# Norm sums four at a time in column strips, projections by pairs of blocks with token tiles outside, pointwise bias off TensorE

## What was changed

Norm sums of all tiles but the last of norm 4: four squares are summed by four matmuls into the four 32-partition strips of one bank (`tile_position`), with 32 columns of the constant matrix. At the end of a tile ScalarE copies the bank to RSTD ("npart"), and one fp32 matmul with SEL adds the four strips ("ncomb") ahead of the root. `proj_rest` walks blocks in pairs with the token tile outside. The ring slots of `wo` go 0 to 3 in turn, with loads released ahead of "aend". The bias matmuls of pw2 go; the squares and the scaling of norm 1 add G1B = gate x bias instead, and GpSimd adds it to X during the first FFN.

```diff
-            out += [(("wo", b), (0, 1, 2, 0, 1, 2, 3, 0)[b]) for b in range(8)]
-            turn = 1
+            out += [(("wo", b), b % 4) for b in range(8)]
+            turn = 0
...
-    pend, nsq = [], [0]
-    left = {}
-    last_sum = {}
+    pend, nsq, calls = {}, [0], [0]
+    taken, done4, freed_by = {}, {}, {}
 
     def norm_sq(nm, c, t, key):
-        add(("sq", nsq[0], NORM_LAY[nm], c, t, key))
-        pend.append((nm, t, nsq[0]))
+        g = nsq[0]
         nsq[0] += 1
-
-    def norm_flush(keep):
-        while len(pend) > keep:
-            nm, t, g = pend.pop(0)
-            k = left.get((nm, t), KC)
-            add(("ss", g, nm, t, k == KC, k == 1))
-            left[(nm, t)] = k - 1
-            last_sum[(nm, t)] = g
+        add(("sq", g, nm, c, t, key, freed_by.get(g - NSQ)))
+        assert g < NSQ or g - NSQ in freed_by
+        pend.setdefault((nm, t), []).append((g, calls[0]))
+
+    def norm_flush(lag):
+
+        calls[0] += 1
+        for (nm, t), waiting in pend.items():
+            if (nm, t) == (4, 2):
+                while waiting and calls[0] - waiting[0][1] >= lag:
+                    g = waiting.pop(0)[0]
+                    k = taken.get((nm, t), 0)
+                    add(("ss", (g,), nm, t, k == 0, k == KC - 1))
+                    taken[(nm, t)], done4[(nm, t)], freed_by[g] = k + 1, g, ("ss", g)
+                continue
+            while len(waiting) >= 4 and calls[0] - waiting[3][1] >= lag:
+                four = tuple(waiting.pop(0)[0] for _ in range(4))
+                k = taken.get((nm, t), 0)
+                add(("ss", four, nm, t, k == 0, k == KC - 4))
+                taken[(nm, t)], done4[(nm, t)] = k + 4, four[3]
+                freed_by.update(dict.fromkeys(four, ("ss", four[3])))
+
+    def norm_part(nm, t):
+        assert taken[(nm, t)] == KC
+        if (nm, t) != (4, 2):
+            add(("npart", nm, t, done4[(nm, t)]))
 
     def norm_finish(nm, t):
-        assert left[(nm, t)] == 0
-        add(("nfin", nm, t, last_sum[(nm, t)]))
+        if (nm, t) != (4, 2):
+            add(("ncomb", nm, t))
+        add(("nfin", nm, t, done4[(nm, t)]))
...
+        norm_part(nm, 2)
+        yield
         norm_finish(nm, 2)
...
-        add(("hbias", t, wide))
-        norm_flush(0)
...
-    def proj_rest(wname, li, lay, nm, bl, xkey, bias):
-        items = [(b, h, t) for b in bl[:-2] for h in range(2) for t in range(3)]
-        items += [(b, h, t) for t in range(3) for b in bl[-2:] for h in range(2)]
-        late, gen, done = [], None, set()
-        key = None
+    def proj_rest(wname, li, lay, nm, bl, xkey):
+        items = [(b, h, t) for p in range(0, len(bl), 2) for t in range(3) for b in bl[p:p + 2] for h in range(2)]
+        late, gen, key, parted, done = [], None, None, [], set()
         for x, (b, h, t) in enumerate(items):
             n = 2 * b + h
             key = ("grp", wname, n, t)
-            add(("grp", wname, n, t, x % 4, bias))
+            add(("grp", wname, n, t, x % 4))
             if not any(it[0] == b for it in items[x + 1:]):
                 release((wname, b), key)
-            if li == 0 and (b, h, t) in ((4, 1, 2), (5, 1, 2)):
-                mod(0, 36 + b, 7)
-            norm_flush(0)
+            if li == 0 and x in (1, 4):
+                mod(0, 40 + x // 4, 7)
+            norm_flush(1)
             add(("resid", li, lay, n, t, x % 4, key, xkey(n, t)))
             late.append((n, t))
             while len(late) > (0 if x + 1 == len(items) else 1):
...
                 norm_sq(nm, m, mt, ("res", li, m, mt))
             if gen is not None:
                 pump(gen, 5)
+            if parted:
+                pt_ = parted.pop(0)
+                if gen is not None:
+                    pump(gen, 40)
+                norm_finish(nm, pt_)
+                gen = norm_apply(nm, pt_, key)
             for tt_ in range(3):
-                if left.get((nm, tt_), KC) == 0 and tt_ not in done:
-                    if gen is not None:
-                        pump(gen, 40)
+                if taken.get((nm, tt_), 0) == KC and tt_ not in done:
                     done.add(tt_)
-                    norm_finish(nm, tt_)
-                    gen = norm_apply(nm, tt_, key)
+                    norm_part(nm, tt_)
+                    parted.append(tt_)
+        assert not parted and len(done) == 2
         pump(gen, 40)
         return last_tile(nm, key)
 
-    gen_in = proj_rest("pw2", 0, 0, 1, [4, 5, 6, 7], lambda n, t: ("xr", t, n // 4), True)
+    gen_in = proj_rest("pw2", 0, 0, 1, [4, 5, 6, 7], lambda n, t: ("xr", t, n // 4))
...
-        gu(0, 0, 0, 1)
+        gu(0, 0, 1, 1)
...
+                if li == 0 and it[1] < 6:
+                    for c in range(4 * it[1] - 8, 4 * it[1] - 4):
+                        add(("xbias", 0, c))
...
-                    if t > 0 and b == 0 and h == 2:
+                    if t > 0 and n == 1:
+                        norm_part(nm, t - 1)
+                    if t > 0 and n == 2:
                         norm_finish(nm, t - 1)
...
+    advance()
     add(("aend",))
...
-                        mm(PS[HEADB[n]][:, 0:TN[t]], w[:, k, 128 * (n % 2):128 * (n % 2) + 128], hv(k, 0, t), k == 0, False)
-                elif kind == "hbias":
-                    t, wide = a
-                    pe.wait_ge(*at("brow"))
-                    for n in range(wide):
-                        i = mm(PS[HEADB[n]][:, 0:TN[t]], BROW[0:33, 128 * n:128 * n + 128], ONER[0:33, 0:TN[t]], False, True)
-                    i.then_inc(*on(("hb", t)))
+                        i = mm(PS[HEADB[n]][:, 0:TN[t]], w[:, k, 128 * (n % 2):128 * (n % 2) + 128], hv(k, 0, t), k == 0, k == KC - 1)
+                    if k == KC - 1:
+                        i.then_inc(*on(("hb", t)))
                 elif kind == "ss":
-                    g, nm, t, first, last = a
+                    four, nm, t, first, last = a
                     bi, n = NORM_BANKS[nm][t], CN[NORM_LAY[nm]][t]
                     if first:
                         claim(bi)
-                    pe.wait_ge(*at("sq", g))
-                    mm(PS[bi][:, 0:n], ONESB[:], SQ[g % NSQ][:, 0:n], first, last).then_inc(*on(("ss", g)))
+                    for x, g in enumerate(four):
+                        pe.wait_ge(*at("sq", four[-1]))
+                        if len(four) == 1:
+                            i = mm(PS[bi][:, 0:n], ONESB[:], SQ[g % NSQ][:, 0:n], first, last)
+                        else:
+                            i = mm(PS[bi][32 * x:32 * x + 32, 0:n], ONESB[:, 0:32], SQ[g % NSQ][:, 0:n], first, last,
+                                   tile_position=(0, 32 * x))
+                    i.then_inc(*on(("ss", four[-1])))
+                elif kind == "ncomb":
+                    nm, t = a
+                    bi, n = NORM_BANKS[nm][t], CN[NORM_LAY[nm]][t]
+                    pe.wait_ge(*at("npart", nm, t))
+                    mm(PS[bi][:, 0:n], SEL[:], RSTD[:, t % 2, 0:n], True, True).then_inc(*on(("ncomb", nm, t)))
                 elif kind == "grp":
-                    wname, n, t, bi, bias = a
+                    wname, n, t, bi = a
                     pe.wait_ge(*at("w", wname, n // 2))
                     w, m = block((wname, n // 2)), 128 * (n % 2)
                     claim(bi)
                     if wname == "pw2":
                         for k in range(KC):
-                            mm(PS[bi][:, 0:TN[t]], w[:, k, m:m + 128], hv(k, 0, t), k == 0, False)
-                        i = mm(PS[bi][:, 0:TN[t]], BROW[0:33, 128 * n:128 * n + 128], ONER[0:33, 0:TN[t]], False, True)
+                            i = mm(PS[bi][:, 0:TN[t]], w[:, k, m:m + 128], hv(k, 0, t), k == 0, k == KC - 1)
...
-                    g, lay, c, t, key = a
+                    g, nm, c, t, key, free = a
+                    lay = NORM_LAY[nm]
                     q.wait_ge(*at(*key))
-                    if g >= NSQ:
-                        q.wait_ge(*at("ss", g - NSQ))
-                    act(cv3(SQ[g % NSQ][:, 0:CN[lay][t]], lay, t), xv(c, lay, t), AF.Square).then_inc(*on(("sq", g)))
+                    if free:
+                        q.wait_ge(*at(*free))
+                    if nm == 1:
+                        i = act(SQ[g % NSQ][:, 0:384], xv(c, 0, t, True), AF.Square, bias=G1B[:, c, 0:1])
+                        if t == 2:
+                            for s in range(2):
+                                i = act(SQ[g % NSQ][:, 384 + 16 * s:400 + 16 * s], X[:, c, 1152 + 16 * s:1168 + 16 * s], AF.Square,
+                                        bias=G1B[:, c, 1 + s:2 + s])
+                    else:
+                        i = act(cv3(SQ[g % NSQ][:, 0:CN[lay][t]], lay, t), xv(c, lay, t), AF.Square)
+                    i.then_inc(*on(("sq", g)))
                 elif kind == "nfin":
+                    nm, t, g = a
+                    n, bi = CN[NORM_LAY[nm]][t], NORM_BANKS[nm][t]
+                    if (nm, t) != (4, 2):
```

(85 more changed lines are left out.)

## The computation

```python
def conv_module(h, state, w_pw1, b_pw1, w_dw, b_dw, ln_g, ln_b, w_pw2, b_pw2):
...
    z = jax.nn.silu(layer_norm(z, ln_g, ln_b))
    return z @ w_pw2 + b_pw2, up[:, T:]
...
    for i in range(DEPTH):
        mod = jax.nn.silu(c) @ p['w_mod'][i] + p['b_mod'][i]
        sh1, sc1, g1, sh2, sc2, g2 = jnp.split(mod, 6, axis=-1)
        h = modulate(rms_norm(x, p['norm_mix'][i]), sh1, sc1)
...
        x = x + g1[:, None, :] * y
        h = modulate(rms_norm(x, p['norm_ffn'][i]), sh2, sc2)
        x = x + g2[:, None, :] * swiglu(h, p['w_gu'][i], p['w_down'][i])
    return rms_norm(x, p['norm_out']), jnp.stack(new_conv), jnp.stack(new_k), jnp.stack(new_v)
```

## Baseline

| | before |
|---|---|
| time, median of 3 (lowest to highest) | 3377.22 us (3233.38 to 3575.98) |
| the profiled execution: time, span | 3233.23 us, 3232.2 us |
| spans of the 8 cores in it | 3214.7 to 3232.2 us |
| granted TensorE clock, by core | 0.970 to 0.973 |
| TensorE busy | 3002.0 us (93%) |
| VectorE, ScalarE, GpSimd busy | 1178.7, 673.8, 266.0 us |
| chain that ended last, TensorE's share | 85% |
| TensorE idle before ACT-made SCR tiles | 81.0 us in 26 waits, the longest 30.6 |

### One profiled run, no edit

How to read it: one execution, slowest core, us unless ns; L and a number is a source line. 1 busy time by engine, 2 the same in 40 slices (tenths; PEclk the granted TensorE clock), 3 DMA queues, 4 the chain that set the end, 5 groups by cost and what they waited for, 6 DMA issues and landing times.

```text
span 3232.2 us, 55884 instructions; the slowest of 8 cores (3214.7 to 3232.2 us)
## 1 busy us (share of the span) xinstructions
PE 3002.0 (93%) x21834; PEld 1805.9 (56%) x21834; DVE 1178.7 (36%) x2585; ACT 673.8 (21%) x1413; POOL 266.0 (8%) x438
## 2 busy tenths in 40 slices
PE   1299997999999999999999999999999999999997
PEld 0055554455555555555555556566666666666664
DVE  0443334533144122141321758935132323131417
ACT  1132223422000000000001568824100000000012
POOL 0000001001000000000000113401000000000000
PEclk9599998999999999999999999889999999999999
DMA  9956775544776677777774222233443544454443
GB/s 194 195 108 129 139 139 120 139 87 90 125 124 112 114 129 131 128 125 125 123 128 79 43 59 61 56 66 66 70 75 53 92 79 69 76 77 69 77 78 109
DMA packets 78913, 327.77 MB, mean 101 GB/s; under 512 B 20849, under 2 KB 39921, under 8 KB 44465
## 3 DMA queue, kind: packets, MB, share of 16 engines
q0 software_dynamic: 41200, 283.66, 50.3%
q1 hardware_dynamic: 37458, 40.54, 4.3%
HBM read 593.07 MB, written 10.19 MB: 187 GB/s over the span
## 4 chain that ended last, share of the span: by engine, by line
PE 85%; DVE 6%; issue 3%; ACT 2%; DMA 2%; SPq 2%; another core or an unknown queue 1%; DVEq 0%; POOL 0%; ACTq 0%; POOLq 0%
PE ps L751 85%; SPq L1567 1%; DVE X L1200 1%; DMA X<-xT 1%; ACT SCR L1004 1%; DVE SCR L1197 1%; DVE SCR L1369 1%; DVE X L1197 1%; ACT HB L1004 1%; DMA UBraw<-UBraw 1%; DVE UBraw L1462 0%; DVE SCR L1250 0%; ACT UBraw L1004 0%; DVE RING L1197 0%
## 5 line engine op out<-in xcount | busy, mean ns | idle before, releaser
L751 PE MATMUL ps<-HB,RING 128*128 128x384 bf16 (+2 forms) x11712 | 1926.1, 324 | 45.4 <-ACT HB L1004 24.6
L751 PEld LDWEIGHTS ps<-HB,RING 128*128 128x128 bf16 x11712 | 1137.2, 98 | 783.1 <-issue 87.2
L751 PE MATMUL ps<-UBraw,RING 128*128 128x384 bf16 (+3 forms) x5248 | 814.8, 313 | 1.8 <-ACT UBraw L1004 0.8
L751 PEld LDWEIGHTS ps<-UBraw,RING 128*128 128x128 bf16 x5248 | 493.3, 98 | 302.7 <-issue 19.7
L1200 DVE SCALAR_TENSOR_TENSOR X<-ps,MOD,X 128x16 f32<-128x16 f32 (+2 forms) x1120 | 453.3, 445 | 437.8 <-PE ps L751 435.4
L1197 DVE TENSOR_TENSOR UBraw<-ps,SCR 128x384 bf16<-128x384 f32 (+2 forms) x264 | 144.3, 547 | 1164.1 <-PE ps L751 1159.3
L1004 ACT ACTIVATE SCR<-ps 128x384 f32<-128x384 f32 (+4 forms) x314 | 155.3, 495 | 1756.2 <-PE ps L751 1756.0
L1004 ACT ACTIVATE SCR<-X 128x384 bf16<-128x384 f32 (+3 forms) x224 | 135.4, 608 | 251.5 <-DVE X L1200 245.8
L751 PE MATMUL ps<-SCR,ONESB 128*32 128x296 bf16 (+3 forms) x368 | 85.8, 339 | 78.6 <-ACT SCR L1004 74.9
L1508 POOL DMA_DIRECT2D RING<-wgu x88 | 46.8, 531 | 1135.4 <-PE ps L751 1119.9
L751 PE MATMUL ps<-RING,SCT 128*32 128x512 bf16 x768 | 61.9, 413 | 55.7 <-DMA RING<-wmod 33.1
(11 more groups left out here) (107 smaller groups left out, 1124.6 us busy)
## 6 DMA issues: line engine op xcount, KB each, us to landing
RING<-wmod POOLq DMA_DIRECT2D x96, 1024.0 KB, 13.6
RING<-wgu POOLq DMA_DIRECT2D x88, 1024.0 KB, 8.5
RING<-wdn POOLq DMA_DIRECT2D x40, 1024.0 KB, 9.2
RING<-wpw POOLq DMA_DIRECT2D x24, 1024.0 KB, 14.2
RING<-wqkv POOLq DMA_DIRECT2D x10, 1024.0 KB, 8.7
X<-xT SPq DMA_DIRECT2D x4, 2368.0 KB, 54.1
RING<-wo POOLq DMA_DIRECT2D x8, 1024.0 KB, 7.9
X<-xT SPq DMA_DIRECT2D x8, 768.0 KB, 4.4
```

Source lines behind the costliest of these rows:

```text
L751: return nc.tensor.matmul(out, lhsT=lhsT, rhs=rhs, start=start, stop=stop, **kw)
```

## Measured

About level: a run takes 0.45% more time than it did.

The changed kernel takes 3252.85 us in the median of 7 runs, beside 3238.14 us for the kernel before in the same comparison. The ratio is 1.0045, with a 95% interval of 1.003 to 1.006: slower by some 15 us. It is taken over the undisturbed runs of either kernel; in the others the cores of one die or both ran up to 14% longer at a lower granted clock. The profiled execution took 3247.2 us, its span is 3246.2 us.

A forecast was written before the change was run, and what follows sets the result against it. It took the kernel to be bound by TensorE, busy 93% of the span. From 3233 us it took 21 us of TensorE time and added 8 us of starving: 3220 us; it predicted 3219 us, range 3192 to 3252.

The forecast's parts named there:

- Net, 21 us fewer on TensorE.: Norm sums and pw2 bias: 21.7 us gained by strips, 8.4 by dropped bias matmuls, less 9 us for combining.
- The strips with the combining matmuls: Eleven norm tiles: four slots in place of sixteen gain 21.7 us; the added combining matmuls cost 9 us.
- The bias was put at 8.4: Second pointwise projection, first layer: removing 48 bias matmuls gives TensorE back 8.4 us.
- the eleven combining matmuls: End of eleven norm tiles: added fp32 matmuls, about 0.88 us each at 384 columns, 9 us in all.
- So TensorE should starve for about 4 us at each of the two, 8 us together: pw2 blocks 6 and 7: pairing makes their weight loads late, adding 8 us of TensorE waiting.
- The extra hop through ScalarE: Norm tile ends: no cost in the sum; 2 us at each of eleven tiles only in the slower case.
- its way to a slower kernel: Late pw2 loads (34 us instead of 8) plus 2 us exposed at eleven norm tiles: 3268 us; slower, chance 0.05.
- The bias under the FFN: Pointwise bias moved to GpSimd under the first FFN, needed only several weight blocks later: counted as nothing.
- Idle time was priced by its own length: pw2's two late loads: 8 us of TensorE starving was added to the time as 8 us.

## Review

### Why the prediction was wrong

It forecast 3219 us, 14 us less than before, with a range of 3192 to 3252 us. Measured was a ratio of 1.0045, 15 us more: 3252.85 us in the median, 3247.2 us in the profiled execution.

**The main cause is the new norm schedule.** Summing in strips needs a second step behind the last sum of a tile (a copy on ScalarE, then the combining matmul, then the root), and the plan moves two things for it. The root stands one projection group later in the projections, in K/V and in the first FFN blocks. And in the last down projection of each layer a square has a lead of two groups before its sum, where it had three. With pairs and bias moved but the norm code of before, the kernel took 1.0009 of before. With the new schedule but sums still made in 16 matmuls a tile, it took 1.005. Per core, from the start of pw2 (the second pointwise projection) on, that is 2676.2 and 2689.9 us: 13.7 us for the schedule, without one strip. With the strips it is 2689.0 us, so they gave back 0.9 us.

No run tried the later root and the shorter lead apart, but the traces of these two kernels place most of the 13.7 us. The two last down projections take 4.4 and 5.0 us of it (78.4 to 82.8 and 88.1 to 93.1 us), and the root is not later there. On core 4, in layer 0, it comes 30.1 us after the stage's start in both. What moved is the sum: it stands one group of eight matmuls (1.46 us) earlier in TensorE's order, and its wait for the first square behind the root grew from 2.58 to 4.05 us. ScalarE's root and TensorE's sum, norm code of before (stage from 1765.7 us) and then new schedule (from 1761.2 us):

```profile
1795.75 0.58 ACT L1009 ACTIVATE SCR<-ps,EPSC 128x384 f32<-128x384 f32 x1
1801.47 0.48 PE L750 MATMUL ps<-SCR,ONESB 128*128 128x384 bf16 x1 [2.58 <-ACT SCR L1009]
```

```profile
1791.33 0.58 ACT L1037 ACTIVATE SCR<-ps,EPSC 128x384 f32<-128x384 f32 x1
1797.06 0.48 PE L778 MATMUL ps<-SCR,ONESB 128*128 128x384 bf16 x1 [4.05 <-ACT SCR L1037]
```

In K/V it is the root: it comes 3.0 us later after the stage's start, and the stage takes 2.8 us more. The first FFN blocks take 1.9 and 1.1 us more. With strips on top the shares are others. Against the norm code of before, the changed kernel takes 3.9 us more in the rest of pw2, 2.8 in K/V, 1.1 and 2.0 in the first FFN blocks, but only 0.8 and 3.4 in the two last down projections.

Each change can be split by what TensorE did from pw2 on, mean of the 8 cores: idle (no matmul in flight), lost to the clock (half of the time in which a matmul was in flight and the granted clock was at its lower level, 1.2 GHz), and the rest, its work. Each row is the difference of two profiled executions.

| step | work | idle | clock | sum |
|---|---|---|---|---|
| bias off TensorE | -15.0 | +5.2 | +3.5 | -6.3 |
| pairs of blocks, new slots | 0.0 | +5.9 | +3.6 | +9.5 |
| schedule for two-step sums | -0.4 | +5.8 | +8.3 | +13.7 |
| strips and combining | -5.5 | +7.4 | -2.9 | -1.0 |
| all | -20.9 | +24.3 | +12.5 | +15.9 |

Point by point:

- *"Net, 21 us fewer on TensorE."* Right in the sum, 20.9 us, but by luck: two errors cancel. The strips with the combining matmuls were put at 21.7 - 9 = 12.7 us and gave 5.5. The bias was put at 8.4 and gave 15.0. In both, going from full matmuls to ones of another shape and back costs some 0.2 us on top of the slot (shown at the end). The sum left that out, so it gave the strips too much and the bias too little. A third error is small: the eleven combining matmuls were put at 9 us from the mean latency of smaller ones; the least slots seen are 0.43, 0.65 and 0.70 us for 256, 384 and 416 columns, which makes 6.9 us.
- *"So TensorE should starve for about 4 us at each of the two, 8 us together"*, at the loads of the paired blocks. Right in kind and about in size. The kernel with pairs and the bias move spends 9.5 us more than with the bias move alone, 8.1 of them in the rest of pw2; 5.9 of the 9.5 are idle time and 3.6 the lower clock.
- *The extra hop through ScalarE priced at nothing in the sum.* This is the step that failed. The prediction asked what the norm costs TensorE, not when its result comes out or how far ahead its squares are made. It had the hop only as its way to a slower kernel (2 us at each of eleven tiles, 22 us), and the shorter lead nowhere. The new schedule and the strips with their combining matmuls, put together at a gain of 12.7 us, cost 12.8 us: 13.7 for the schedule, less 0.9 for the strips. So most of the loss came from the places that the plan made for the hop, and not from the hop itself, which was absent where the 13.7 us were measured.
- *The bias under the FFN counted for nothing.* The additions on GpSimd kept nobody waiting, and the long FFN stretch is 997.0 us in all kernels. But with the bias moved alone the FFN's first two blocks went from 39.8 to 42.1 us. Two things got slower on the way to them: a square of the last tile became three instructions, 1.00 us in place of 0.54, and VectorE's scaling of a chunk takes 0.61 us in place of 0.57. Their shares were not tried apart.
- *Idle time was priced by its own length.* The clock came on top with half as much as the idle time: 12.5 us beside 24.3.

The combining matmul also stops TensorE in its own order. In the changed kernel, at the start of the FFN of layer 0 (TensorE, then ScalarE; start us, us, instruction, idle before):

```profile
728.71 2.77 PE L774 MATMUL ps<-HB,RING 128*128 128x384 bf16 x16
738.40 1.73 PE L774 MATMUL ps<-SCR,SEL 128*128 128x416 f32 x2 [6.92 <-ACT SCR L1033]
739.92 1.49 PE L774 MATMUL ps<-HB,RING 128*128 128x384 bf16 x4
```

```profile
735.49 0.71 ACT L1033 ACTIVATE HB<-SCR,MOD,AMB 128x384 bf16<-128x384 f32 x1 [0.40 <-DVE SCR L1248]
736.55 1.30 ACT L1033 ACTIVATE HB<-SCR,MOD,AMB 128x384 bf16<-128x384 f32 x2 [0.35 <-DVE SCR L1248]
737.76 0.49 ACT L1033 ACTIVATE SCR<-ps 128x416 f32<-128x416 f32 x1
740.22 0.61 ACT L1033 ACTIVATE SCR<-ps,EPSC 128x416 f32<-128x416 f32 x1 [1.97 <-PE ps L774]
```

The copy of 0.49 us stands behind the scaled chunks of the tile before, TensorE waits 6.92 us for it, and projection groups that need none of it stand behind the combining matmul. With the last tiles summed the old way this stage fell from 43.2 to 40.9 us, and its like in layer 1 from 40.8 to 38.3. It is the smaller part all the same: K/V kept its later root and its 42.8 us, TensorE had 4.5 us more work with the longer sums, and the cores took 2.4 us less in all, with the kernel's ratio at 1.0043 where it was 1.0045.

### What to carry to other kernels

Fewer matmuls for a reduction pay only if its result comes out as early as before: follow the dependent chain (last sum, copy, combine, root, scaling) and price where each link stands in every engine's order. Look at the lead of what feeds it too: a sum placed one group of 1.46 us earlier, behind the same square, waited 1.47 us longer. A result that TensorE has to finish itself, behind a copy on a busy engine, turns that engine's queue into TensorE's. Where a tuned kernel gets several changes at once, take them one at a time: here the bias move alone was 0.25% faster than before, and was buried under the other two.

### What the runs showed of the hardware

**Going from full matmuls to strips or to fewer rows costs about 0.1 us, and about 0.1 us back.** TensorE before and after, at full clock (start us, us, instruction):

```profile
679.83 1.14 PE L751 MATMUL ps<-HB,RING 128*128 128x384 bf16 x6
680.90 0.33 PE L751 MATMUL ps<-UBraw 33*128 33x384 bf16 x1
681.17 0.34 PE L751 MATMUL ps<-SCR,ONESB 128*128 128x384 bf16 x1
681.34 2.76 PE L751 MATMUL ps<-HB,RING 128*128 128x384 bf16 x16
```

```profile
1774.75 4.71 PE L774 MATMUL ps<-UBraw,RING 128*128 128x384 bf16 x28
1779.39 0.35 PE L774 MATMUL ps<-SCR,ONESB 128*32 128x384 bf16 x4
1779.67 5.38 PE L774 MATMUL ps<-UBraw,RING 128*128 128x384 bf16 x32
```

Full matmuls of 384 columns start 0.163 us apart. The bias matmul of 33 rows starts 1.07 us after the first of six, not 0.98, and the next full one 0.27 us behind it, not 0.16: it costs 0.37 us. The four strips start 4.64 us after the first of 28, not 4.55, and the next full matmul comes 0.28 us later: 0.37 us for four, where four single sums cost 0.65. Over the 8 cores the step into the other shape and the step out of it take 0.258 and 0.265 us in the median of 160 bias matmuls between full ones, and 0.256 and 0.269 us in that of 105 groups of strips. So a group of four saves 0.28 us, not the 0.49 that a stream of strips suggests; over 44 groups that is 12.3 us in place of 21.7. The convolution hides this, as it stays in strips for 136 matmuls on end.

The Trainium skill, page "TensorEngine Tiling (Array Packing)", section "Key Properties", says "Mode switching requires drain"; it gives no price. These rows agree with it for the strips, with 0.09 to 0.12 us a switch beside the slot of one matmul. The 33 rows cost as much. That they count as another tiling mode is a guess: no run here takes the number of rows and the mode apart.

**Waits of a few us were followed by the lower clock.** In the changed kernel the granted clock is 0.76 from 720 to 730 us, behind an idle stretch of 4.2 us, and 0.75 from 730 to 740 us, in which one of 6.9 us ends; in the kernel before, with waits of at most 2.9 us there, core 4 kept 1.00 from 717.3 to 757.2 us. The length of one wait does not settle it: in that kernel the granted clock is 0.83 from 1787 to 1797 us, around a wait of 2.6 us.
